# Means of squares of heads and output groups: one fp32 product replaced by two products of rounded parts

### What is the reference?

```python
def rmsnorm(x, w):
    xf = x.astype(jnp.float32)
    y = xf * lax.rsqrt(jnp.mean(xf * xf, axis=-1, keepdims=True) + EPS)
    return (y * w.astype(jnp.float32)).astype(x.dtype)

def group_rmsnorm(y, w):
    b, s, _ = y.shape
    yg = y.astype(jnp.float32).reshape(b, s, N_OUT_GROUPS, HEAD_DIM)     # HEAD_DIM = 64, s = 512
    yg = yg * lax.rsqrt(jnp.mean(yg * yg, axis=-1, keepdims=True) + EPS)
    return (yg.reshape(b, s, D_MIX) * w.astype(jnp.float32)).astype(y.dtype)
...
        proj = h @ w_in[l]
        ...
        y_sb = from_heads(stick_breaking_attention(to_heads(q_a), to_heads(k_a), to_heads(v_a)))
        qh = rmsnorm(to_heads(q_b), q_norm_w[l])
        kh = rmsnorm(to_heads(k_b), k_norm_w[l])
        y_ch = from_heads(chunked_relpos_attention(qh, kh, to_heads(v_b), rel_bias[l]))
        y_cv = short_conv_mixer(g_b, g_c, x_c, conv_w[l])
        y = group_rmsnorm(jnp.concatenate([y_sb, y_ch, y_cv], axis=-1), out_norm_w[l])
        x = x + y @ w_out[l]
```

### Which lines change?

For norms 0 to 13, ScalarE makes the fp32 square and then its copy rounded to fp32r, VectorE subtracts to get the low part, and TensorE adds two fp32r products with a rounded copy of the block matrix, `blk64r`. The parts lie in memory that is free then: the old square buffer for even norms, tiles of `z1`, `gl` or `ab` for odd ones. Norms 14 and 15 stay one fp32 product. In a beat the means are now multiplied directly behind the projection chunks, ahead of values, transposition and turned values, where before they came last.

```diff
+        def square_parts(m):
+
+            if m % 2 == 0:
+                return sqb[:, 0, :], sqr[:, 1, :], sqr[:, 0, :]
+            if m < 4:
+                return z1[:, GB + 1, :], gl[:, GB - VB, :], gl[:, GB + 1 - VB, :]
+            return ab[:, 2, :], abr[:, 3, :], abr[:, 2, :]
...
+            act.wait_ge(sem("cst_in"), 16)
+            act.activation(blk64r, blk64, ACT.Copy).then_inc(sem("blk_r"), 1)
...
-                act.activation(sqb[:, m % 2, :], z1[:, z, :], ACT.Square).then_inc(sem("hn_sq"), 1)
+                square, high_part, _ = square_parts(m)
+                act.activation(square, z1[:, z, :], ACT.Square).then_inc(sem("hn_sq"), 1)
+                act.wait_ge(sem("hn_sq"), m + 1)
+                act.activation(high_part, square, ACT.Copy).then_inc(sem("hn_sh"), 1)
...
             def norm_mean(m):
 
                 pe.wait_ge(sem("b5"), BANK5.index(m))
-                pe.wait_ge(sem("hn_sq"), m + 1)
-                nc.tensor.matmul(ps[:, 5, :], blk64, sqb[:, m % 2, :], start=True, stop=True).then_inc(sem("hn_mm"), 1)
+                if m >= WHOLE_NORM:
+                    pe.wait_ge(sem("hn_sq"), m + 1)
+                    nc.tensor.matmul(ps[:, 5, :], blk64, sqb[:, m % 2, :], start=True, stop=True).then_inc(sem("hn_mm"), 1)
+                else:
+                    if m == 0:
+                        pe.wait_ge(sem("blk_r"), 1)
+                    pe.wait_ge(sem("hn_sl"), m + 1)
+                    _, high_part, low_part = square_parts(m)
+                    nc.tensor.matmul(ps[:, 5, :], blk64r, high_part, start=True, stop=False)
+                    nc.tensor.matmul(ps[:, 5, :], blk64r, low_part, start=False, stop=True).then_inc(sem("hn_mm"), 1)
...
                 in1_chunks(beat_chunks(n))
+                if n in GROUP_BEAT:
+                    norm_mean(GROUP_NORMS[GROUP_BEAT[n]])
+                if n in HEAD_BEAT:
+                    norm_mean(HEAD_NORMS[HEAD_BEAT[n]])
                 if n >= 3:
                     values(n - 3)
                 if 0 <= n - 2 < CH_STEPS:
                     turn(n - 2)
                 if n in VALUE_BEAT:
                     turn_values(f"v{VALUE_BEAT[n]}", VB + VALUE_BEAT[n])
-                if n in GROUP_BEAT:
-                    norm_mean(GROUP_NORMS[GROUP_BEAT[n]])
-                if n in HEAD_BEAT:
-                    norm_mean(HEAD_NORMS[HEAD_BEAT[n]])
...
+            def square_low(m):
+
+                square, high_part, low_part = square_parts(m)
+                dve.wait_ge(sem("hn_sh"), m + 1)
+                dve.tensor_tensor(low_part, square, high_part.bitcast(F32), ALU.subtract).then_inc(sem("hn_sl"), 1)
...
                 if n >= 2 and any(t % 2 for t in tiles_done_in(n - 2)):
                     weight_low(g)
                     g += 1
+                if n + 1 in GROUP_BEAT:
+                    square_low(GROUP_NORMS[GROUP_BEAT[n + 1]])
+                if n + 1 in HEAD_BEAT:
+                    square_low(HEAD_NORMS[HEAD_BEAT[n + 1]])
```

More of the change, by code:

```diff
@@ L76 @@
 GROUP_NORMS = {0: 4, 1: 5, 2: 10, 3: 11, 4: 12, 6: 13, 5: 14, 7: 15}
+WHOLE_NORM = 14
 GROUP_ORDER = [0, 1, 2, 3, 4, 6, 5, 7]
@@ L211, in esb @@
             return (stack or early).enter_context(nc.sbuf_tensor(name, shape, dt))
+        rounded = ExitStack()
+        tmp_r = esb("tmp_r", [P, 2 * S + 128], F32R, stack=rounded)
+        sqr = esb("sqr", [P, 2, S], F32R, stack=rounded)
+        rounded.close()
+        blk64r = tmp_r[:, 2 * S:2 * S + P]
         tmp_all = esb("tmp_all", [P, 2 * S + 128])
@@ L224, in build @@
         vst = esb("vst", [P, 2, NT, P], stack=one)
+        ab_views = ExitStack()
+        abr = esb("abr", [P, NT, S], F32R, stack=ab_views)
+        ab_views.close()
         ab = esb("ab", [P, NT, S], stack=one)
@@ L640, in group_square @@
                 act.wait_ge(sem("hn_mm"), m - 1)
-                act.activation(sqb[:, m % 2, :], yT[:, j, :], ACT.Square).then_inc(sem("hn_sq"), 1)
+                if m >= WHOLE_NORM:
+                    act.activation(sqb[:, m % 2, :], yT[:, j, :], ACT.Square).then_inc(sem("hn_sq"), 1)
+                else:
+                    square, high_part, _ = square_parts(m)
+                    act.activation(square, yT[:, j, :], ACT.Square).then_inc(sem("hn_sq"), 1)
+                    act.wait_ge(sem("hn_sq"), m + 1)
+                    act.activation(high_part, square, ACT.Copy).then_inc(sem("hn_sh"), 1)
             def norm_read(m):
@@ L1760, in _ @@
             z1_tile(7)
+            square_low(0)
             masked(1)
@@ L1763, in _ @@
             weight_low(5)
+            square_low(1)
             softplus(2)
@@ L1770, in _ @@
             weight_low(6)
+            square_low(2)
             softplus(3)
             z1_tile(11)
+            square_low(3)
             masked(3)
```

### What did one profiled run look like?

How to read it: one execution, slowest core, us unless ns; L and a number is a source line. 1 busy time by engine, 2 the same in 40 slices (tenths; PEclk the granted TensorE clock), 3 DMA queues, 4 the chain that set the end, 5 groups by cost and what they waited for, 6 DMA issues and landing times.

```text
span 2646.9 us, 33797 instructions
## 1 busy us (share of the span) xinstructions
PE 2617.0 (99%) x12608; PEld 2114.8 (80%) x12608; DVE 1597.6 (60%) x2388; ACT 1034.2 (39%) x1334; POOL 431.6 (16%) x179
## 2 busy tenths in 40 slices
PE   8999999999999999999999999999999999999998
PEld 6767888888776788888888888888888888888886
DVE  4467211213999986579988988888344444444444
ACT  4555322214357763232223455555322222222223
POOL 0001455542012104434444000000000000000000
PEclk9999999999999999999999999999999999999999
DMA  5112222222222222223333454464565555555552
GB/s 184 49 49 80 95 95 95 99 95 95 93 83 80 68 84 97 95 99 143 143 143 143 167 214 185 187 237 191 206 222 190 191 193 196 195 195 194 194 194 95
DMA packets 121735, 374.36 MB, mean 141 GB/s; under 512 B 7552, under 2 KB 73216, under 8 KB 92736
## 3 DMA queue, kind: packets, MB, share of 16 engines
q1 hardware_dynamic: 117968, 333.74, 35.8%
q10 hardware_dynamic: 2016, 35.26, 3.4%
q0 software_dynamic: 1680, 4.46, 0.6%
HBM read 301.86 MB, written 69.21 MB: 140 GB/s over the span
## 4 chain that ended last, share of the span: by engine, by line
PE 92%; DVE 6%; ACT 1%; issue 1%; DMA 0%; POOL 0%; POOLq 0%; DVEq 0%; ACTq 0%
PE ps L1066 29%; PE ps L1068 28%; PE ps L1067 28%; DVE z L1952 3%; PE ps L1581 2%; DVE wl L1673 1%; PE ps L1172 0%; PE ps L1539 0%; PE ps L1361 0%; PE ps L1245 0%; ACT wh L548 0%; PE ps L1350 0%; PE ps L1256 0%; PE ps L1374 0%; PE ps L1272 0%
## 5 line engine op out<-in xcount | busy, mean ns | idle before, releaser
L1066 PE MATMUL ps<-hh,wh 128*128 128x512 f32 x1968 | 784.1, 398 | 10.3 <-DVE wl L1679 8.0
L1068 PE MATMUL ps<-hh,wl 128*128 128x512 f32 x1968 | 768.9, 391 | 0.0
L1067 PE MATMUL ps<-hl,wh 128*128 128x512 f32 x1968 | 767.7, 390 | 0.0
L548 ACT ACTIVATE wh<-raw 128x2048 fp32r<-128x2048 f32 x217 | 414.8, 1912 | 775.6 <-PE ps L1068 774.3
L2241 DVE TENSOR_TENSOR wl<-raw,wh 128x2048 fp32r<-128x2048 f32 x101 | 231.2, 2289 | 433.1 <-ACT wh L548 433.1
L1066 PEld LDWEIGHTS ps<-hh,wh 128*128 128x128 f32 x1968 | 370.5, 188 | 100.3 <-issue 15.7
L1068 PEld LDWEIGHTS ps<-hh,wl 128*128 128x128 f32 x1968 | 370.4, 188 | 79.8
L1067 PEld LDWEIGHTS ps<-hl,wh 128*128 128x128 f32 x1968 | 371.0, 189 | 74.9 <-issue 1.0
L1067 PE MATMUL ps<-gal,wh 128*128 128x512 f32 x1024 | 398.3, 389 | 0.0
L1066 PE MATMUL ps<-gah,wh 128*128 128x512 f32 x1024 | 398.3, 389 | 0.0
L1068 PE MATMUL ps<-gah,wl 128*128 128x512 f32 x1024 | 398.3, 389 | 0.0
(11 more groups left out here) (264 smaller groups left out, 3020.9 us busy)
## 6 DMA issues: line engine op xcount, KB each, us to landing
raw<-in_w_slots SPq DMA_DIRECT2D x217, 1024.0 KB, 4.8
a_spill<-ast SPq DMA_DIRECT2D x64, 512.0 KB, 2.6
gate_table<-stage ACTq DMA_DIRECT2D x8, 4096.0 KB, 13.0
at<-a_spill SPq DMA_DIRECT2D x64, 512.0 KB, 5.8
tt<-gate_table SPq DMA_DIRECT2D x64, 512.0 KB, 6.9
lnb<-z POOLq DMA_DIRECT2D x36, 64.0 KB, 2.0
xT<-in_x SPq DMA_DIRECT2D x4, 512.0 KB, 7.1
bt<-in_rel_tiles POOLq DMA_DIRECT2D x1, 2048.0 KB, 10.6
```

The lines of the kernel that those rows point to most:

```text
L548: act.activation(wh[:, b, :], raw[:, b, :], ACT.Copy).then_inc(sem("w_hi"), 1)
L1066: nc.tensor.matmul(bank, whi, xhi, start=start, stop=False)
L1067: nc.tensor.matmul(bank, whi, xlo, start=False, stop=False)
L1068: return nc.tensor.matmul(bank, wlo, xhi, start=False, stop=stop)
```

### How long did it take before?

| what | value |
|---|---|
| median time of three runs | 2646.95 us |
| the profiled execution's own time | 2648.76 us |
| its span | 2646.9 us |
| TensorE busy over the span | 2617.0 us (99%) |
| VectorE, ScalarE busy over the span | 1597.6 us (60%), 1034.2 us (39%) |
| share of TensorE in the chain that ended last | 92% |
| granted TensorE clock, mean of the span | 0.998 |
| from 60 to 245 us, where all 16 norms lie: ScalarE waited for the transposition's product (L1256) | 29.5 us in 12 waits |
| same stretch: ScalarE waited for the means' product (L1172) | 16.6 us in 9 waits |
| from 130 to 150 us (20 us): TensorE, VectorE, ScalarE busy | 20.00, 13.15, 13.27 us |

### What did the forecast say?

The prediction took TensorE's own queue to bound the kernel where the change acts. Thirteen savings of 0.40 us less 0.46 us for one norm gave 4.8 us, with added work free: 2642.2 us, range 2640.7 to 2644.8.

### Did it help?

The kernel needs nearly the same time, 0.17% less.

| | before | after |
|---|---|---|
| median time (20 runs each, on the same chip) | 2647.22 us | 2642.88 us |
| lowest to highest | 2645.71 to 2648.73 us | 2642.21 to 2643.92 us |
| ratio, with its 95% interval | 1 | 0.9983 (0.9977 to 0.9989) |

A forecast was written before the change was run, and what follows sets the result against it.

The forecast's parts named there:

- TensorE bounds this stretch: Stretch of the norms: TensorE's own queue sets the pace; from 130 to 150 us it is busy all 20.00 us.
- a pair saves 0.40 us: Each mean of norms 0 to 13: 0.86 us on TensorE becomes 0.46 us for two fp32r products.
- One norm is not saved and even costs: Last mean of the beats: free behind the last transposition, where TensorE waited; ahead of it the pair costs 0.46 us.
- The sum: Whole stretch of the norms: 13 x 0.40 - 0.46 = 4.8 us saved, expected to reach the end whole.
- No stall from the added work: Beats: VectorE's subtraction ahead of the scaling of scores leaves one to two microseconds in most beats, so no stall.
- The way to the other side: Ten beats: VectorE's subtraction waits for the copy and stalls TensorE 0.7 us each; 7.0 lost against 4.8 won, 2649.2 us.
- ScalarE paid out of slack: ScalarE: 14 added copies of 0.62 us each have room, since it waits 29.5 us for transpositions.
- The point: Whole kernel: the single predicted time, 2642.2 us.

### Why was the prediction right?

The main cause: the shorter product. With the parts made and everything else as in the change, but the mean still one fp32 product at its old place, the kernel took 2647.22 us against 2647.16 us before. With the two fp32r products put in that kernel in place of the fp32 one, and nothing else of weight, it took 2642.90 us. That is the whole gain.

**TensorE bounds this stretch, and a pair saves 0.40 us.** The claim was 0.86 us for the fp32 product against two starts of 0.23 us. Between two marks in the traces with 12 means between them, 147.80 us became 142.96 us, 0.403 us for each. With the low product left out as well, 2.75 us more went, 0.229 us for each.

**One norm is not saved and even costs.** The claim was that the last mean of the beats, the steps of chunked attention (norm 13), had stood where TensorE waits for ScalarE anyway, and that ahead of the last transposition its 0.46 us is paid. From ScalarE's copy of that transposition to the mean of norm 14 it is 5.36 us before and after, though norm 13 no longer lies in it. From the last scores of chunked attention to the mean of norm 14, the piece in which norms 12 and 13 are multiplied, it is 21.35 us before and 21.39 us after. With the new place alone, in the kernel before, this piece grew by 0.83 us and the rest by 0.01 us; with the old place put back in the changed kernel it shrank by 0.45 us. The change's second half, the new place of the mean, brought nothing in this stretch: 0.30 us are lost by it, 0.45 at norm 13 less 0.15 won over the 12 means ahead, which was not forecast.

**The sum.** Thirteen savings less the one cost, 4.8 us, were forecast (with a pair at 2 x 0.228 us, 13 x 0.404 - 0.456; the rounded terms 0.40 and 0.46 would give 4.7), and the stretch from the scores of the second round of stick-breaking attention to the mean of norm 14 went from 169.15 to 164.35 us, 4.80 us. The whole program gained 4.3 us, with 2.9 to 6.1 in its interval. From norm 14 to the end the code of all six profiled kernels is the same, and it took between 2413.17 us (with the parts made and the fp32 product kept) and 2414.94 us (with the old place put back): that scatter between executions is larger than the 0.5 us that remain between this stretch and the medians, so what the half microsecond is stays open.

**No stall from the added work.** The way to the other side was that VectorE's subtraction, standing ahead of the scaling of scores and waiting for ScalarE's copy, holds back the next scores, 0.7 us in each of ten beats. It does wait and it does stand in the way. In the timeline of the kernel after:

```profile
161.43 0.69 DVE L1797 TENSOR_TENSOR abr<-ab,abr 128x512 fp32r<-128x512 f32 x1 [1.36 <-ACT abr L653]
162.04 1.22 DVE L1836 SCALAR_TENSOR_TENSOR z<-ps,bt 128x1024 f32<-128x1024 f32 x1
```

TensorE's next scores:

```profile
164.35 0.49 PE L1283 MATMUL ps<-z 64*128 64x128 f32 x4
```

The scaled scores are ready at 163.26 us and the next scores start at 164.35 us: 1.1 us were left. Of the eight subtractions that stand right ahead of such a scaling with scores behind it, seven left 1.0 to 1.8 us and one 3.2 us, as expected. ScalarE's waits for transpositions and the waits of TensorE's scores for VectorE, in the kernel after from 60 to 240 us (total, times, longest):

```profile
ACT z L751 <- PE ps L1294: 23.2, 12, 2.8
...
PEld ps L1283 <- DVE z L1783: 0.7, 1, 0.7
...
PE ps L1283 <- DVE z L1836: 0.3, 1, 0.3
```

Before the change the scores waited the same 0.7 and 0.3 us, once each. ScalarE paid out of slack: its waits for transpositions fell from 29.5 us (60 to 245 us) to 23.2 us. That the copies and subtractions with the fp32 product kept left the stretch up to norm 14 at 169.14 us, against 169.15 before, shows that this work was free with the mean at its old place. At the new place the list of waits has none of TensorE's in front of the two products of a pair (L1209, L1210).

**The size on the dial.** The point was 2642.2 us and the median 2642.88 us; 0.27 us of the difference is that the kernel before itself took 2647.22 us in this comparison and 2646.95 us in the runs that the prediction went by.

### What carries over to other kernels?

Where one engine's queue is full, a shorter instruction pays its difference in start-to-start time each time it runs; count those that stand in front of a wait apart, for they are free already: here the one that was moved out of that place cost 0.45 us more. Work handed to the other engines is free as long as it ends before the next instruction of the full queue needs its results, and here 1.0 us of slack was enough. A gain of 0.2% is better read between two marks inside the trace than from whole times: these marks met the forecasts to 0.05 us in three of four kernels and to 0.15 us in the fourth, while whole medians could not tell the two placings apart.

### What did the runs show that was not expected?

A pair of fp32r products among fp32 products has starts further apart than the 0.23 us of two in a row of their kind: with the old place in the changed kernel the second product of a pair starts 0.31 us after the first (138.65 to 138.96 us), and the fp32 scores 0.33 us after the second (139.29 us). At the new place the pair stands behind other fp32r products and its two starts lie 0.22 us apart (138.01 to 138.23 us). Yet the pair cost 0.46 us at the old place and 0.45 us at the new one in the same beat. The starts show what makes up for it: the pair starts 0.41 us after the first of the transpositions (138.24 to 138.65 us), where the scores, with no pair between, start 0.59 us after it (138.92 to 139.51 us). Why that is so no run here shows.

The Trainium skill, page "TensorE: Matmul & The Clock Gate", section "Back-to-back issue gap", gives 216 ns for an isolated gap of 512 columns and about 131 ns for a sustained stream of weight loads and matmuls. The streams here, each product with its own weight load, run at 228 ns at a granted clock of 0.998 (the 2.4 GHz level), near the first figure and far from the second; for these streams the measured time decides.
